# First units of the next FFN placed between the last rows of the mixers' output projections

## What was changed

Ahead of each of the first three mixers the units of the FFN behind it are opened. `ahead` runs the next unit of token tile 0 (weight pairs q 0 to 2, six units), and the mixers call it after some of their last rows: six times in the first mixer, three in the second, six (five in the second group) in the third. `ffn_in` skips units that have been run, and holds three weight pairs open for all token tiles where it held two. `gb` is laid out as three blocks by token tile, so that the early units write only its first bytes, and the mixers' buffers are moved so that what is needed late lies elsewhere; the first mixer's sample loads (items 8 to 11) go to two of the four `xr` buffers where they had all four.

```diff
-    def ffn_in(g, l, s, nts, lead, gains_fn, begin=None):
-        MODE.chain = 'all'
+    def ffn_open(g, l, s):
+        done = {}
+        have = set()
 
         def unit(q, jj, nt):
+            if (q, jj, nt.off, nt.n) in have:
+                return
+            have.add((q, jj, nt.off, nt.n))
             need(nt)
             u = number()
             s0, w0 = w_get((g, 'fi', l, s, q, 0))
             done['u'] = ('upp', u)
             S.pump()
 
-        done = {}
+        return unit, done
+
+    def ffn_in(g, l, s, nts, lead, gains_fn, begin=None, opened=None):
+        MODE.chain = 'all'
+        unit, done = opened or ffn_open(g, l, s)
 ...
+            if ti in fill:
+                fill[ti]()
 ...
+        def xrbuf(i):
+
+            return i % NXB if i < 8 else 2 + i % 2
+
         def xr_pump():
-            while nit['next'] < min(len(items), nit['i'] + NXB) and xr_load():
+            while nit['next'] < len(items) and busy[xrbuf(nit['next'])] is None and xr_load():
                 pass
 
         def xr_load():
             i = nit['next']
             ct, hf = items[i]
-            b = i % NXB
+            b = xrbuf(i)
 ...
+            busy[b] = i
 ...
+                busy[b4] = None
 ...
+        def outp(tl, fin, fill=()):
+            for ti, t in enumerate(tl):
                 ln_need('s' if t.idx == 8 else t.idx // 2)
                 b, f = row_pair(taus, t.idx, (g, 0, 1, t.idx))
                 for kb in range(4):
                     S.pump()
                 hold(b, b + 1)
                 spawn_m(t, (g, 0, 1, t.idx), b)
+                for _ in range(fill[ti] if fill else 0):
+                    ahead()
 ...
-        outp(taus[3:4], False)
+        outp(taus[3:4], False, (1,))
         if smp:
             conv('s', ALL)
         for i in range(4):
             w_free([(g, 'W', i)], wconv[i])
         WS.slow = S.now + SLOW + 20.0
-        outp(taus[4:6], False)
-        outp(taus[6:8], not smp)
+        outp(taus[4:6], False, (1, 2))
+        outp(taus[6:8], not smp, (1, 1))
 ...
-                 [(g, 'bo', kb) for kb in range(4)], 8, spawn_m)
+                 [(g, 'bo', kb) for kb in range(4)], 8, spawn_m, 0, {5: ahead, 6: ahead, 7: ahead})
 ...
-        outp(nts[1].taus, False)
+        outp(nts[1].taus, False, (0, 1, 1))
         S.need(('sp', 2))
-        outp(nts[2].taus, True)
+        outp(nts[2].taus, True, (1, 2, 1))
 ...
-                (mixer_a, mixer_b, mixer_c)[l](g, nts, taus)
-                ffn_in(g, l, 1, nts, 2, gains_f1)
+                opened = ffn_open(g, l, 1)
+                first = iter([(q, jj) for q in range(3) for jj in range(2)])
+
+                def ahead(unit=opened[0], first=first, nt=nts[0]):
+                    for q, jj in first:
+                        unit(q, jj, nt)
+                        break
+
+                (mixer_a, mixer_b, mixer_c)[l](g, nts, taus, ahead)
+                ffn_in(g, l, 1, nts, 3, gains_f1, None, opened)
 ...
-        gb = A.at(G0, [NJ, NT], BF16)
+        gb = [A.at(G0 + NJ * 384 * 2 * i, [NJ, (384, 384, 320)[i]], BF16) for i in range(3)]
 ...
-        yb_b = A.at(o, [8, NT], BF16); o += 8 * NT * 2
 ...
+        o = G0 + GSZ - 8 * NT * 2
+        yb_b = A.at(o, [8, NT], BF16); o += 8 * NT * 2
 ...
-        ub = [A.at(o + i * 12288, [8, 384], F32) for i in range(2)]; o += 2 * 12288
-        vb = [A.at(o + i * 4096, [D], F32) for i in range(2)]; o += 2 * 4096
+        ub = [A.at(o + (20480, 0)[i], [8, 384], F32) for i in range(2)]
+        vb = [A.at(o + (12288, 16384)[i], [D], F32) for i in range(2)]; o += 2 * 12288 + 2 * 4096
```

More of the change, by code:

```diff
@@ L48, in __init__ @@
         self.fold = P == 64
+        self.blk = min(idx // 3, 2)
     @property
@@ L578, in row, with tok_rows @@
         return rowdone[r]
-    def tok_rows(site, taus, src, ready, keys, nk, spawn, skew=0):
+    def tok_rows(site, taus, src, ready, keys, nk, spawn, skew=0, fill={}):
         MODE.chain = 'B'
@@ L624, in spawn_f, with mixer_a @@
         S.spawn(t.idx, chain(r, t, b, True))
-    def mixer_a(g, nts, taus):
+    def mixer_a(g, nts, taus, ahead):
         smp = g == 0
@@ L629, in mixer_a @@
         xrfree = [()] * NXB
+        busy = [None] * NXB
         gsfree = [(), ()]
@@ L721, in conv_c @@
             i = nit['i']
-            b4 = i % NXB
+            b4 = xrbuf(i)
             n = NS if ct == 's' else CT
@@ L837, in mixer_a @@
         MODE.chain = 'B'
-        def outp(tl, fin):
-            for t in tl:
+        def outp(tl, fin, fill=()):
+            for ti, t in enumerate(tl):
                 ln_need('s' if t.idx == 8 else t.idx // 2)
@@ L873, in make_plan, with mixer_b @@
     haloed = {}
-    def mixer_b(g, nts, taus):
+    def mixer_b(g, nts, taus, ahead):
         smp = g == 0
@@ L927, in mixer_b, with mixer_c @@
         tok_rows((g, 1, 1), taus, 'yb', lambda kb, t: (ykey[t.idx, 2 * kb], ykey[t.idx, 2 * kb + 1]),
-                 [(g, 'bo', kb) for kb in range(4)], 8, spawn_m)
+                 [(g, 'bo', kb) for kb in range(4)], 8, spawn_m, 0, {5: ahead, 6: ahead, 7: ahead})
     hkeep = {}
-    def mixer_c(g, nts, taus):
+    def mixer_c(g, nts, taus, ahead):
         if g == 0:
@@ L1594, in tensor_program @@
                     _, r, t, b, f, kb, nk, src, s, ready = st
-                    lhs = {'gb': gb, 'xn': xn, 'yb': yb_b}[src]
+                    lhs = {'gb': gb[t.blk], 'xn': xn, 'yb': yb_b}[src]
+                    lcol = t.col - 384 * t.blk if src == 'gb' else t.col
                     wv = slot(s, [2, D])
@@ L1602, in tensor_program @@
                             dst = psp(b)[64 * hf:64 * hf + 64, 0:512] if t.fold else psb(b + hf)
-                            m = e.matmul(dst, lhsT=lhs[:, kc, t.sl], rhs=wv[:, k2, hf * 512:(hf + 1) * 512], start=(kc == 0), stop=(kc == nk - 1))
+                            m = e.matmul(dst, lhsT=lhs[:, kc, lcol:lcol + t.P], rhs=wv[:, k2, hf * 512:(hf + 1) * 512], start=(kc == 0), stop=(kc == nk - 1))
                     m.then_inc(*up(('row',) + r + (kb,)))
@@ L1933, in vector_program @@
                     e.wait_ge(*at(('silu', u)))
-                    e.tensor_tensor(out=gb[:, j, nt.sl], in0=psb(b + 1)[:, 0:n], in1=sg[x_][:, 0:n], op=ALU.mult).then_inc(*up(('gb', u)))
+                    e.tensor_tensor(out=gb[min(nt.off // 384, 2)][:, j, nt.off % 384:nt.off % 384 + n], in0=psb(b + 1)[:, 0:n], in1=sg[x_][:, 0:n], op=ALU.mult).then_inc(*up(('gb', u)))
                 elif k == 'feps':
```

## What the kernel has to compute

```python
for i in range(DEPTH):
    g = norm_g[i]
    f = swiglu(rmsnorm(h, g[0]), ffn_w_in[i, 0], ffn_w_down[i, 0])
    h = h + FFN_HALF * rmsnorm(f, g[1])
    xm = rmsnorm(h, g[2])
    # mixer 0: GLU, causal conv of width 31, LayerNorm, swish, a_w_out
    # mixer 1: gated conv of width 3, b_w_out
    # mixer 2: gelu, LayerNorm, chunk mixing, gate, c_w_out
    # mixer 3: causal pooling, d_w_group
    h = h + rmsnorm(m, g[3])
    f = swiglu(rmsnorm(h, g[4]), ffn_w_in[i, 1], ffn_w_down[i, 1])
    h = h + FFN_HALF * rmsnorm(f, g[5])

def swiglu(x, w_in, w_down):            # D_MODEL 1024, D_FF 2816
    gate, up = jnp.split(x @ w_in, 2, axis=-1)
    return (jax.nn.silu(gate) * up) @ w_down
```

## The kernel as it stood

| what | value |
|---|---|
| time, median of 3 runs | 4709.79 us (lowest 4709.29) |
| profiled execution | 4722.93 us, span of its slowest core 4721.4 us |
| granted TensorE clock of that core, mean | 0.987 |
| PE busy (matmuls) | 4561.9 us, 97% |
| DVE / ACT / POOL busy | 35% / 28% / 13% |
| chain that ended last: PE / DMA / DVE / ACT | 89% / 3% / 2% / 2% |
| idle of PE ahead of its rows (L1603) | 25.3 us |
| idle of PE ahead of the units' first group (L1586) | 12.1 us |

### Profiler output for the unedited kernel

The page is one execution under the profiler, slowest core; times in us unless marked ns, Lnnn a source line. Parts: engine busy times, 40 slices in busy tenths (PEclk is TensorE's granted clock), DMA queues, the critical chain, the costliest instruction groups (busy, mean ns, idle before and its releaser), DMA issues.

```text
span 4721.4 us, 83135 instructions; the slowest of 8 cores (4688.2 to 4721.4 us)
## 1 busy us (share of the span) xinstructions
PE 4561.9 (97%) x30378; PEld 2714.5 (57%) x30378; DVE 1663.7 (35%) x2577; ACT 1316.6 (28%) x2738; POOL 602.5 (13%) x1099
## 2 busy tenths in 40 slices
PE   8998999999999899998999979999999998999999
PEld 5554656556565465655656556565665654656564
DVE  3245232372322532235232443223723235232522
ACT  3234122242222422224121232222422224121521
POOL 2111111120111210101111011011111112010110
PEclk9998999999999999999999989999999999999999
DMA  9558637264262653623667376373653626435351
GB/s 179 99 116 141 108 69 134 52 120 92 46 119 50 114 90 57 108 46 66 111 133 117 63 135 119 55 125 54 124 92 60 122 57 119 86 61 111 59 105 41
DMA packets 297733, 442.65 MB, mean 94 GB/s; under 512 B 160815, under 2 KB 206063, under 8 KB 297326
## 3 DMA queue, kind: packets, MB, share of 16 engines
q0 software_dynamic: 87840, 319.79, 40.5%
q1 hardware_dynamic: 209502, 117.55, 11.5%
HBM read 705.68 MB, written 18.60 MB: 153 GB/s over the span
## 4 chain that ended last, share of the span: by engine, by line
PE 89%; DMA 3%; DVE 2%; issue 2%; ACT 2%; SPq 1%; POOL 0%; DVEq 0%; ACTq 0%; POOLq 0%
PE ps L1603 28%; PE ps L1586 26%; PE ps L1591 26%; PE ps L1686 4%; PE ps L1704 1%; PE ps L1694 1%; SPq L2406 1%; PE ps L1636 1%; PE ps L1641 1%; DMA big<-wst 1%; DMA big<-xg 1%; DVE big L1961 1%; ACT big L1807 1%; ACT big L1796 1%; DMA big<-big 1%
## 5 line engine op out<-in xcount | busy, mean ns | idle before, releaser
L1603 PE MATMUL ps<-big 128*128 128x512 bf16 (+1 forms) x6800 | 1461.5, 382 | 25.3 <-DVE big L1945 14.2
L1586 PE MATMUL ps<-big 128*128 128x384 bf16 (+4 forms) x8544 | 1446.4, 313 | 12.1 <-DMA big<-big 12.1
L1591 PE MATMUL ps<-big 128*128 128x384 bf16 (+4 forms) x8544 | 1441.8, 312 | 0.2 <-issue 0.2
L1934 DVE TENSOR_TENSOR big<-ps,big 128x384 bf16<-128x384 f32 (+4 forms) x1068 | 555.0, 520 | 1883.5 <-PE ps L1591 1850.7
L1603 PEld LDWEIGHTS ps<-big 128*128 128x128 bf16 (+1 forms) x6800 | 647.1, 99 | 797.1 <-issue 59.7
L1586 PEld LDWEIGHTS ps<-big 128*128 128x128 bf16 x8544 | 832.2, 98 | 448.8 <-issue 23.9
L1591 PEld LDWEIGHTS ps<-big 128*128 128x128 bf16 x8544 | 833.1, 98 | 436.3 <-issue 8.2
L1790 ACT ACTIVATE big<-ps 128x384 f32<-128x384 f32 (+4 forms) x1068 | 491.0, 461 | 1922.8 <-PE ps L1586 1917.6
L2269 POOL DMA_DIRECT2D big<-wst x608 | 325.7, 542 | 2493.2 <-PE ps L1591 2031.9
L2273 POOL TENSOR_TENSOR big<-big 128x1 f32<-128x1 f32 x425 | 258.2, 608 | 1495.7 <-ACT big L1816 1380.4
L1945 DVE TENSOR_TENSOR big<-ps,big 128x1024 f32<-128x1024 f32 x192 | 234.6, 1223 | 524.8 <-ACT big L1796 520.4
(11 more groups left out here) (165 smaller groups left out, 1427.9 us busy)
## 6 DMA issues: line engine op xcount, KB each, us to landing
big<-wst POOLq DMA_DIRECT2D x608, 512.0 KB, 8.9
big<-gains SPq DMA_DIRECT2D x52, 512.0 KB, 6.0
big<-xg SPq DMA_DIRECT2D x48, 284.0 KB, 6.4
big<-xp SPq DMA_DIRECT2D x16, 512.0 KB, 6.2
yp<-big SPq DMA_DIRECT2D x16, 512.0 KB, 3.5
big<-xg SPq DMA_DIRECT2D x16, 283.0 KB, 9.8
xg<-big SPq DMA_DIRECT2D x32, 96.0 KB, 5.5
big<-xgs SPq DMA_DIRECT2D x12, 256.0 KB, 8.5
```

What stands on the lines that cost most here:

```text
L1586: m = e.matmul(psb(b)[:, 0:n], lhsT=gv[:, kc, jj * 128:(jj + 1) * 128], rhs=xn[:, kc, nt.sl], start=(kc == 0), stop=(kc == 7))
L1591: m = e.matmul(psb(b + 1)[:, 0:n], lhsT=uv[:, kc, jj * 128:(jj + 1) * 128], rhs=xn[:, kc, nt.sl], start=(kc == 0), stop=(kc == 7))
L1603: m = e.matmul(dst, lhsT=lhs[:, kc, t.sl], rhs=wv[:, k2, hf * 512:(hf + 1) * 512], start=(kc == 0), stop=(kc == nk - 1))
L1934: e.tensor_tensor(out=gb[:, j, nt.sl], in0=psb(b + 1)[:, 0:n], in1=sg[x_][:, 0:n], op=ALU.mult).then_inc(*up(('gb', u)))
```

## Expected

TensorE was taken to bound the kernel, busy 97% of the span. 36 us given back, less 20 for weights and 8 for sample loads, made 8 us gained, 4702 us; likeliest 4700 us, range 4670 to 4728.

## Measured

Slower: a run takes 0.67% more time than it did.

The changed kernel is slower: the five runs that are compared took 4731.75 to 4762.05 us, four of them at most 4736.94 (4709.29 and 4709.79 us before), a ratio of 1.0067 with a 95% interval of 1.0052 to 1.0081, some 31 us (24 to 38). Times are compared on undisturbed runs only, with 4762.05 us among them although two of its cores show a granted clock of 0.98, and of the profile with four buffers only cores 0 to 3, whose clock was undisturbed, are read.

The account below looks back on a forecast made before the run.

Parts of the forecast that it names:

- the time would stay within 2%: Whole kernel: no measurable difference at 2%, chance 0.96; faster or slower by over 2%, 0.02 each.
- the chain of one token tile has longer before the next one is wanted: Ends of the six mixers: units between sets of rows give back about two thirds of some 45 us idle, 30 us.
- The clock: TensorE over the six mixers: of perhaps 12 us of lost clock, 6 us are given back.
- The two-buffer loads: First mixer: the sample's last two convolution loads start only when the first two buffers are used; about 8 us new, once.
- The weights: First mixer: the FFN's second and third weight pairs, asked for late, make two groups wait 10 us each, 20 us.
- the 4675 it names for that case: First mixer: if the FFN's weights come in time, the kernel takes 4675 us.
- the named way to the slower side: First mixer: both new waits, for weights and for sample loads, come in full and TensorE's clock falls after them, 4735 us.

Follow-up runs that it names:

- the profile with four buffers: The changed kernel with its early units, but the sample's four loads go to all four buffers again and the gated store's buffers come first; ratio 1.0043.

## Review

### Why the prediction was wrong

The forecast was 4700 us, within 4670 to 4728, an unmeasurable gain of 8 us; the compared runs of the changed kernel took 4731.75 to 4762.05 us, a ratio of 1.0067, slower. That the time would stay within 2% was right. The main cause is that TensorE, which bounds the kernel, ran its matmuls in program order, and each mixer's first early unit was put ahead of work that could have run sooner, before its own operand had been transposed. At the end of the third mixer in the second group that unit waited 11.03 us; the rows behind it had their banks free at 3986.89 and started at 3998.77. TensorE's waits, as a mean of the eight cores, rose from 137.9 to 160.8 us, as much as the mean core's span in the profiled executions (4699.4 to 4722.1 us). With the early units taken out and all else kept the ratio was 1.0007, 28 of the 31 us; with them one token tile's rows later in two of the three mixers it was 1.0017.

**The step that failed: "the chain of one token tile has longer before the next one is wanted", for 30 us of idle time given back.** It took the units as filler that is always ready. But a unit of token tile 0 needs its taus 0, 1 and 2 normalised and transposed, and in the third mixer it stood only two sets of rows, 8 to 10 us, behind tau 2's. Waits on the rows fell as foreseen, from 20.8 to 5.8 us; but waits of units for transposes rose from 11.5 to 46.2 us, and part of the rows' waits only went over into these (about 4 of the 11.03 us had passed when the rows' banks were free). Nor was there much to win: over the whole span of the kernel before, these two kinds of wait came to 32.3 us, so 30 us would have been nearly all of them. In the kernel before, the latency could be read: a DMA wait before the second token tile's units of up to 5.1 us, though two sets of rows and four units, about 17 us, stood in between. Placed 8 to 10 us behind tau 2's rows in the second and third mixers, a unit had to wait. No run here shows a placement that gains.

The Trainium skill says in "PSUM — Partial Sum Buffer", section "Engine vs sequencer instructions", that matmuls start and complete in program order. The trace agrees: the rows of tau 5 stood behind a unit that waited 11.03 us.

**The clock.** 6 us were forecast as given back; none were, and on balance none were lost. The windows of the changed kernel at that unit (span, busy us of PE, PEld, DVE, ACT, POOL, then the granted clock, DMA share, GB/s):

```profile
3982.00:3994.00 12.00, 0.97 (x5) 0.23 (x3) 7.57 (x10) 1.44 (x3) 0.55 (x1) 0.63 0.30 57
3994.00:3997.00 3.00, 3.00 (x11) 1.47 (x10) 0.00 (x0) 0.40 (x1) 0.00 (x0) 0.50 0.00 0
3997.00:4002.00 5.00, 5.00 (x22) 2.27 (x21) 2.72 (x3) 4.00 (x8) 1.21 (x2) 0.83 0.00 0
4004.80:4008.30 3.50, 3.50 (x19) 1.59 (x17) 3.14 (x4) 0.83 (x3) 0.55 (x1) 1.00 0.38 75
```

After 11 us of waiting the granted clock is 0.50, the lower level of 1.2 GHz, and the unit's two groups, which start at 3993.74 and 3996.25 ahead of the rows at 3998.77, follow each other at 2.51 us where full clock takes 1.30: about 2.4 us on top of the wait. Five of the six first waits end in such a slow group of 2.72 us. The Trainium skill, "TensorE: Matmul & The Clock Gate", section "Part 1: The HAM clock gate", has the clock halved after idleness; the 0.50 agrees.

The kernel before paid the same behind its own waits at this place (start us, us, what):

```profile
3973.91 12.86 PE ps L1603 x48
...
4002.30 2.50 PE ps L1586 x8
```

Three sets of rows that take 3.48 us each at full clock take 12.86 us behind a wait of 4.33 us, and a unit's 8 matmuls take 2.50 us behind one of 5.13 us. So the slow stretches moved from the rows to the units. TensorE's busy time, in which they would show, is 4549.2 us before and 4548.9 us after as a mean of the eight cores, and the 22.9 us of added waits alone account for the 22.7 us by which the mean core's span grew.

**The two-buffer loads: right mechanism, wait too small.** 8 us of new waiting were forecast; waits for these loads rose from 2.3 to 17.5 us. What they cost in time is less clear: with all four buffers given back, all of TensorE's waits together fell by 9 us, since other waits came in their place, one of 3.2 us for VectorE ahead of the same convolution; the time fell by some 11 us by the ratios, whose intervals overlap. The missing piece is in the changed kernel's timeline, all engines:

```profile
417.57 0.69 PE L1686 MATMUL ps<-big 128*32 128x64 bf16 x64 [0.15 <-issue]
...
424.06 0.17 DVE L2027 MEMSET big<- 128x128 bf16 x1
...
424.31 4.42 SPq L2448 DMA_DIRECT2D big<-xgs  x8
...
432.79 1.05 PE L1686 MATMUL ps<-big 128*32 128x64 bf16 x64 [14.54 <-DMA big<-xgs]
```

The freed buffer's tail is cleared by VectorE, and that 0.17 us operation starts 6 us after the buffer's last matmul, behind other work of VectorE; only then is the load issued. The sum had counted the load's own time.

**The weights: a wait that did not come.** 20 us were charged for the FFN's second and third weight pairs in the first mixer, by a pace of 7.5 us between loads. The loads were not spaced by that pace there; when the tables' slots came free all four were issued within 2.2 us:

```profile
438.44 2.17 POOL L2302 DMA_DIRECT2D big<-wst  x4 [11.39 <-PE ps L1686]
```

The slowest core's waits hold 0.9 us of rows for weights and none of these units. By the prediction's own terms the time without these waits is 4682 us (36 gained, 8 lost), not the 4675 it names for that case. So the named way to the slower side, 4735 us, both waits in full and the clock falling after them, came near the measured time by luck: the weights' wait did not come, and the units' wait for transposes, which did, was no term of the sum.

### What to carry to other kernels

Before work is moved up as filler on an engine that runs in order, read when its own inputs land, not only when the engine is idle: here 16 to 21 us passed in the second and third mixers from a tile's rows to the first matmul on its transposed form (in the second mixer three sets of rows of 3.48 us and then 6.25 us of waiting), and a unit put 8 to 10 us behind them kept back rows that could have run. Moving it one set of rows later took back most of the loss. When buffers are given up to make room for early work, count the whole chain to their next use, with the small clearing operation that queues on a busy engine.

### What the runs showed of the hardware

A wait's price is more than its length: the 8 matmuls of 384 columns that took 2.72 us behind the wait of 11.03 us took 1.46 us behind one of 1.71 us, where the same unit stood one set of rows later. The price falls on whatever stands behind the wait: there 16 matmuls of rows took 6.11 and not 3.62 us behind a wait of 4.33 us. In sum it did not change: TensorE's busy time, as a mean of the cores, was 4549 to 4551 us in all six kernels. And the last operation of a chain, the transpose by DMA, adds to it after VectorE is done: in the third mixer 3.5 us passed from the end of tau 2's normalisation (3990.26) to the unit that reads its tokens (3993.74).
